# Attention's values as the stationary operand, weight buffers in freed token blocks, and the head gates' sigmoids ahead of the raw gates'

## The chip, the cores and the metric

The kernel runs as one program on the 8 cores of one Trainium2 chip. Each core reads its own copy of the weights and computes one block of 128 of the 1024 tokens. The metric is the device time of the slowest core in microseconds (us). Of each kernel the median of several executions counts.

## What is computed

One layer of a hybrid encoder, in float32. `h` is a modulated RMS norm of `x`. One projection of `h` gives the operands of three token mixers and their gates; each mixer is projected, gated and summed; then come the output projection, a residual, and a gated feed-forward part (FFN).

```python
mod = c_act @ w_ada + b_ada                 # 6 x 1024: shifts, scales, gates
h = rmsnorm(x, norm1_w) * (1 + scale1) + shift1
p = h @ w_in                                # split into the mixers' operands and the gates
o_na  = neighborhood_attention(na_q, na_k, na_v, na_rpb)    # 8 heads of 64, softmax(q k + bias) v
o_gla = gla_branch(...)                     # 4 heads of 128: rmsnorm(o, norm_w) * silu(g)
o_hg  = hgrn2_branch(...)                   # 4 heads of 128: rmsnorm(o, norm_w) * silu(g)
g_na, g_gla, g_hg = split(sigmoid(gates))
merged = g_na * (o_na @ w_proj_na) + g_gla * (o_gla @ w_proj_gla) + g_hg * (o_hg @ w_proj_hgrn)
x = x + gate1 * (merged @ w_out)
h = rmsnorm(x, norm2_w) * (1 + scale2) + shift2
x = x + gate2 * ((silu(h @ w_ffn_gate) * (h @ w_ffn_up)) @ w_ffn_down)
return rmsnorm(x, final_norm_w)
```

## The kernel before

**Pieces.** Every weight comes as a buffer of 128x2048 values (1 MB) in one stream, the list `STREAM`, which SP's queue issues in order. The pieces in that list are numbered: 0 to 13 the keys, values and queries of the two recurrent mixers, 14 and 15 the attention's keys, 16 and 17 its values, 18 and 19 its queries, 20 to 23 the head gates (`g`), 24 to 35 the twelve quarters of the branch gates, 36 to 41 the projections of the branches (two halves of three), 42 to 45 the output projection, 46 to 67 the FFN's gate and up part, 68 to 78 its down part. Between them come the buffers of `w_ada`.

**Split products.** Most products are done as three in fp32r: a value is split into a high part (`HI`, a copy by ScalarE, line 985) and a low part (`LO`, a subtraction by VectorE in the place of the raw buffer, line 543). `high_part` and `low_part` for a later piece are called at places in each engine's program that are worked out ahead (`SPLIT_AT`, `LOW_AT`, `high_ahead`, `low_ahead`); around the attention ScalarE works on the high part of a piece up to three ahead, VectorE on a low part up to two ahead. Each engine runs its own list in order, and semaphores join them. A piece's product on TensorE (line 596) lands in one of three banks in PSUM, and ScalarE or VectorE empties it.

**Buffers.** A planner gives each piece a buffer (`SLOT`) that is free first: four in a ring, and pairs that come free when something else has been used for the last time (`JOINS`): `spread` after piece 17 (in `HS`, the split `h`, around the kernel's own token block), `keys` after the recurrent mixers' output `oa`, `na` after the attention, `bias` after the last gate piece, `gates` after the last projection. SP waits for the last use of the buffer before it issues a load. Since it issues in order, a load that waits holds all behind it. The biases of the eight heads (320 KB each) are loaded in pairs ahead of pieces 21 to 24, the rows of `gate1` and `gate2` (`G1`, `G2`) ahead of piece 29, `xo` ahead of piece 45.

**Attention and what follows.** `attend(k)`, one call on each engine after each of pieces 20 to 29, handles three heads at once. TensorE: the scores of head k into `PG`, the turn (transposition) of the exponents of head k-1 into `PM`, and the values of head k-2 into `PV`, with the turned exponents `NPT` as the stationary operand and `NV` moving, 5 blocks of keys. VectorE adds the bias and takes the maximum; ScalarE takes the exponent with its row sum, and copies the turned exponents from PSUM to one of two `NPT` buffers. After the last head VectorE scales the eight outputs by the inverse sums into `O`. ScalarE turns the head gates `GG` by Silu and the six raw quarters of gates (those computed during the attention) by Sigmoid in one go after piece 29; `head_gates` multiplies `O` by them. After piece 32 (`OT0_AT`) TensorE turns the 8 blocks of the recurrent mixers in `O`, after piece 34 (`OT1_AT`) the 4 blocks of the attention; each is copied as `OTH` by ScalarE (`turn_out`, line 1191) and gets its low part `OTL` by VectorE (`turn_low`, line 1570). Projections follow, with `merge` (lines 1584, 1587) on VectorE, then `MT`, the output projection and `residual` (lines 1596, 1599) on VectorE, whose `X1` TensorE turns (line 749). At piece 42 VectorE first does the low parts of pieces 47 and 48.

Of the kernel before, what the change touches and what calls it, by code (L numbers as in the profile page):

```python
# [6 lines left out]
F32 = mybir.dt.float32  # L7
# [13 lines left out]
RAWS = RING + 10  # L21
SPREAD = (RING, RING + 1)
# [73 lines left out]
def ring_no(p, u):  # L96
# [54 lines left out]

def width_of(p):

    return NLR * KD if p == P_LR else P * KD if PIECES[p]["kind"] == "gk" else COLS
# [14 lines left out]
PM_USES = ([f"kd{c}" for c in range(6)] + ["qt", "oa", "nq", "gt"] + [f"pt{h}" for h in range(8)] + ["ot0", "ot1", "mt0", "mt1"]  # L169
# [19 lines left out]
OT1_AT = OT0_AT + 2  # L189

# [3 lines left out]
CRITICAL = P_NQ + list(range(NA_AT, NA_AT + NA_STEPS)) + [OT0_AT, OT1_AT] + P_PR + P_OUT  # L194
# [24 lines left out]
def build(nc, cvec, prm, cst, xt, xo, stream, lup, bias, nfin, nwb, out):  # L219
    ctx = ExitStack()  # L220
    with ctx:
# [16 lines left out]
        nw_ld = sem("nw_ld")  # L238
# [15 lines left out]
        g_ready, gate_ready, silu_ready, sigm_ready = sem("g_ready"), sem("gate_ready"), sem("silu_ready"), sem("sigm_ready")  # L254
# [3 lines left out]
        max_ready, p_exp, pt_ready, pv_done, ona_ready = (sem("max_ready"), sem("p_exp"), sem("pt_ready"),  # L258
                                                          sem("pv_done"), sem("ona_ready"))
        ot_hi, ot_lo = sem("ot_hi"), sem("ot_lo")  # L260
# [101 lines left out]
        NS = [at(f"NS{k}", wk + k * 3072, [P, NAT]) for k in range(2)]  # L362
        NPT = [at(f"NPT{k}", wk + (2 + k) * 3072, [P, NAT]) for k in range(2)]
        O = at("O", wk + 12288, [P, 12, P])
# [58 lines left out]
        PAIRS = [at(f"PAIR{j}", chunk(15) if j == 7 else chunk(j) + 1024, [P, 2, 256]) for j in range(8)]  # L423
        GATES, GG = PAIRS[0:6], PAIRS[6:8]
        BIAS = [at(f"BIAS{h}", chunk(8 + h) if h < 7 else ss_at, [P, NAT]) for h in range(8)]
# [35 lines left out]
        def _(sp):  # L461
# [3 lines left out]
            for s, e in enumerate(STREAM):  # L465
# [30 lines left out]
                if e == ("w", P_G[1]):  # L496

# [1391 lines left out]
```

## Time and profile before

| | us |
|---|---|
| median of 3 runs | 573.89 (573.49 to 574.19) |
| profiled execution | 573.32 |
| its span, slowest core | 571.5 |
| spans of the 8 cores | 566.6 to 571.5 |
| PE, DVE, ACT, POOL busy | 543.7, 400.2, 321.7, 30.0 |
| DMA | 117.90 MB, mean 206 GB/s |

The times in the profile are from the span's start on the slowest core (core 3). PE is TensorE's matmuls, PEld its weight loads, DVE VectorE, ACT ScalarE, SPq the queue of SyncE that issues the DMAs. L596 is line 596 of the kernel. A bracket at the end of a row of a timeline is the idle time of the engine before it and what ended it. "Issue to landing" is the time of a DMA from its instruction to its semaphore.

### The profile page before, as it was taken

To read this page: it belongs to the slowest core of one execution; us is meant where nothing else is said; L and a number is where in the kernel's file an instruction comes from. 1 tells how busy PE (TensorE), PEld (TensorE's weight loads), DVE (VectorE), ACT (ScalarE), POOL (GpSimd) and SP (SyncE) were. 2 spreads that over 40 slices of the span, in tenths; PEclk is the share of its full clock that TensorE was granted. 3 is DMA by queue.
4 is the path that set the end of the run, shared out by engine and by line. 5 is a ranking of instruction groups with operands and counts; after the bars stand their busy time and mean duration, and the time that the engine had idled before them with its cause. 6 is when DMAs were issued, how large, how long until landed. Compare 5 with 4: busy or idle time off the path is not lost.

```text
span 571.5 us, 9446 instructions; the slowest of 8 cores (566.6 to 571.5 us)
## 1 busy us (share of the span) xinstructions
PE 543.7 (95%) x3774; PEld 478.9 (84%) x3774; DVE 400.2 (70%) x621; ACT 321.7 (56%) x426; POOL 30.0 (5%) x32
## 2 busy tenths in 40 slices
PE   4989999999999999999999999999989988999995
PEld 1368899888877898899999998888988768999995
DVE  3367766799776574587575854755779568999894
ACT  5633443343325652674736346865996268888871
POOL 0000000000000000001456300000000000000000
PEclk9989999999999999999999999999999999999998
DMA  8969896632340705515422129999699999999951
GB/s 239 341 232 246 241 289 190 182 91 67 111 146 2 235 25 154 167 49 164 142 75 75 73 75 271 334 321 328 240 314 282 334 326 329 334 341 318 341 192 38
DMA packets 21939, 117.90 MB, mean 206 GB/s; under 512 B 2168, under 2 KB 6664, under 8 KB 9096
## 3 DMA queue, kind: packets, MB, share of 16 engines
q1 hardware_dynamic: 21896, 117.30, 64.0%
q8 instruction: 30, 0.49, 0.3%
q14 instruction: 13, 0.11, 0.1%
HBM read 116.76 MB, written 0.53 MB: 205 GB/s over the span
## 4 chain that ended last, share of the span: by engine, by line
PE 67%; DVE 12%; ACT 9%; DMA 7%; issue 3%; SPq 1%; ACTq 0%; DVEq 0%
PE BANK L596 44%; DMA RAW<-in_stream 7%; PE PG L615 4%; DVE LO L543 2%; PE PG L772 2%; ACT HI L985 2%; PE PM L759 2%; PE PG L816 2%; DVE XB L1496 2%; PE PG L789 1%; PE BANK L670 1%; DVE PX L1408 1%; PE PG L837 1%; PE BANK L873 1%; PE PV L615 1%
## 5 line engine op out<-in xcount | busy, mean ns | idle before, releaser
L543 DVE TENSOR_TENSOR LO<-RAW,HI 128x2048 fp32r<-128x2048 f32 x72 | 162.1, 2259 | 32.7 <-ACT HI L985 31.2
L596 PE MATMUL BANK<-HI,HS 128*128 128x256 f32 x880 | 162.2, 286 | 2.2 <-DVE LO L543 1.8
L985 ACT ACTIVATE HI<-RAW 128x2048 fp32r<-128x2048 f32 x72 | 136.0, 1893 | 26.3 <-DMA RAW<-in_stream 13.8
L596 PEld LDWEIGHTS BANK<-HI,HS 128*128 128x128 f32 x880 | 137.0, 192 | 4.7 <-DVE LO L543 2.2
L596 PE MATMUL BANK<-LO,HS 128*128 128x256 f32 x440 | 124.4, 283 | 0.0
L596 PE MATMUL BANK<-HS,HI 128*128 128x512 f32 (+1 forms) x384 | 110.5, 366 | 0.0
L596 PEld LDWEIGHTS BANK<-LO,HS 128*128 128x128 f32 x440 | 84.3, 192 | 0.0
L596 PEld LDWEIGHTS BANK<-HS,HI 128*128 128x128 f32 x384 | 69.7, 188 | 10.3 <-issue 0.2
L596 PE MATMUL BANK<-HS,LO 128*128 128x512 f32 (+1 forms) x192 | 69.6, 362 | 0.0
L1339 DVE CUSTOM_DVE_ANT_0 RAW<-RAW,CB 128x1024 f32<-128x1024 f32 x36 | 44.1, 1224 | 26.3 <-DMA RAW<-in_stream 25.2
L596 PE MATMUL BANK<-HI,H2H 128*128 128x256 f32 x168 | 48.6, 290 | 0.4 <-DVE H2L L1612 0.4
L596 PE MATMUL BANK<-HI,H2L 128*128 128x256 f32 x168 | 47.0, 280 | 0.0
L596 PE MATMUL BANK<-LO,H2H 128*128 128x256 f32 x168 | 47.0, 280 | 0.0
L563 POOL TENSOR_TENSOR XB<-PXO 128x384 f32<-128x384 f32 x28 | 29.8, 1094 | 291.6 <-DVE QD L1514 268.4
L596 PEld LDWEIGHTS BANK<-HS,LO 128*128 128x128 f32 x192 | 36.1, 188 | 4.7
L596 PEld LDWEIGHTS BANK<-HI,H2H 128*128 128x128 f32 x168 | 31.7, 189 | 0.8 <-issue 0.8
L596 PEld LDWEIGHTS BANK<-HI,H2L 128*128 128x128 f32 x168 | 31.8, 189 | 0.0
L596 PEld LDWEIGHTS BANK<-LO,H2H 128*128 128x128 f32 x168 | 31.6, 188 | 0.0
L1408 DVE TENSOR_TENSOR_SCAN PX<-FB,CK 128x128 f32<-128x128 f32 x42 | 17.9, 425 | 5.2 <-ACT FB L1146 3.8
L1074 ACT ACTIVATE FB<-BANK 128x512 f32<-128x512 f32 x8 | 4.8, 598 | 29.5 <-PE BANK L596 15.3
L1055 ACT ACTIVATE V<-BANK 128x256 f32<-128x256 f32 x16 | 6.2, 385 | 22.0 <-PE BANK L596 17.1
L1496 DVE TENSOR_TENSOR XB<-XB,K 128x384 f32<-128x384 f32 x14 | 12.1, 865 | 7.7 <-ACT XB L1165 7.5
(293 smaller groups left out, 826.6 us busy)
## 6 DMA issues: line engine op xcount, KB each, us to landing
RAW<-in_stream SPq DMA_DIRECT2D x100, 1024.0 KB, 10.8
XT<-in_xt SPq DMA_DIRECT2D x4, 1024.0 KB, 13.0
BIAS<-in_bias SPq DMA_DIRECT2D x8, 320.0 KB, 8.8
RAW<-in_stream SPq DMA_DIRECT2D x2, 512.0 KB, 5.6
G<-gate_rows SPq DMA_DIRECT2D x2, 512.0 KB, 11.8
CSTG<-in_cst SPq DMA_DIRECT2D x1, 640.0 KB, 6.0
CB<-in_c SPq DMA_DIRECT2D x1, 512.0 KB, 4.2
XO<-in_xo SPq DMA_DIRECT2D x1, 512.0 KB, 11.9
```

The costliest lines, as they stand in the source:

```text
L543: ins = engine.tensor_tensor(part(LO, k, *c), part(RAW, k, *c), high_cols(p, *c).bitcast(F32), ALU.subtract)
L563: tell(engine.tensor_tensor(level_half(l, d, half), v[:, :, :, c], r[:, :, :, c], ALU.subtract), diff_ready[d])
L596: last = pe.matmul(to, l, r, start=(begins and k == 0 and m == 0), stop=(ends and k == n - 1 and m == 2))
L615: last = pe.matmul(to, l[:, t, :], r, start=(t == 0 and m == 0), stop=(t == KF - 1 and m == 2))
L759: last = pe.transpose(PM[:, n * P:(n + 1) * P], src, IDENT)
L772: last = pe.matmul(PG[rows, d * P:(d + 1) * P], KDT[:, n, rows], (VA if d == 0 else V)[:, n, cols], start=(m == 0), stop=(m == len(ns) - 1))
L816: last = pe.matmul(PG[:, lo:hi], NQ[rows, k // 2, :], NK[rows, k // 2, lo:hi], start=True, stop=True)
L985: F(high_cols(p, 0, width), part(RAW, k, 0, width), ACT.Copy).then_inc(hi_done, 1)
L1055: ins = F(V[:, OTHER.index(pos), cols], to[:, 0:256], ACT.Copy)
L1339: step(dve.tensor_tensor_reduce(w, w, CB[:, :], 1.0, 0.0, ALU.mult, ALU.add, MOD[:, to:to + 1]))
L1408: step(dve.tensor_tensor_scan(PX[:, n, 1:], FB[:, pos * P:(pos + 1) * P], ONES, 1.0, ALU.mult, ALU.mult))
L1496: tell(tt(x, x, blocks(m[:, :, :], s)[:, :, :, c], ALU.mult), x_ready)
```

## The change

1. In `attend` on TensorE the values `NV` become the stationary operand (128x64) and the turned exponents move (128 columns). The outputs of two heads go to the two halves of the partitions of `PV`, already turned, and are done in pairs at k = 3, 5, 7 and 9. There are three `NPT` buffers. The inverse sums are spread to 64 columns a head (`RA`), turned by four products with the identity at k = 9 (`rb`), copied by ScalarE to `RB`, and VectorE multiplies `PV` by it and writes the high and low part straight to blocks 8 to 11 of `OTH`, `OTL`. The second turn (`ot1`) is gone.
2. Two buffers more (`early`, from the end of piece 10, one of them until piece 28), in blocks of tokens of `HS` that are no longer read. Gates, head gates and biases move to other places in such blocks (with a stride of a row of `HS`) or in `CB`, `VO` and `SS`. The biases come as heads 0 to 2 ahead of piece 15, 3 and 4 ahead of piece 23, 5 to 7 ahead of piece 25, the store of the gate rows ahead of piece 32, and `G1`, `G2` ahead of piece 36.
3. The head gates: silu(g) is g times sigmoid(g). VectorE multiplies `O` by the raw gates during steps 5 and 6 and by the sigmoids in `SGG` (in place of `NV`, hence the wait for all values) at piece 30. Of the raw gates, ScalarE turns one pair each after pieces 30, 31 and 32.

```diff
-RAWS = RING + 10
-SPREAD = (RING, RING + 1)
+RAWS = RING + 12
+SPREAD = (RING, RING + 1, RING + 10, RING + 11)
...
-         ("gates", P_PR[-1], NP)]
+         ("gates", P_PR[-1], NP), ("early", P_GV1, P_GATE[-1])]
...
+UNTIL[RING + 10] = P_GATE[4]
...
+BIAS_IN = ((0, 1, 2), (3, 4), (5, 6, 7))
+BIAS_AT = [next(e for e in STREAM if SLOT[e] == k) for k in (RING + 11, RING, RING + 2)]
...
+        raw_place += [hs_at + 6 * P * 4, hs_at + 8 * T * 4 + 6 * P * 4]
...
-        NPT = [at(f"NPT{k}", wk + (2 + k) * 3072, [P, NAT]) for k in range(2)]
-        O = at("O", wk + 12288, [P, 12, P])
+        NS = [at(f"NS{k}", wk + k * 2560, [P, NAT]) for k in range(2)]
+        NPT = [at(f"NPT{k}", wk + (2 + k) * 2560, [P, NAT]) for k in range(3)]
+        O = at("O", wk + 14336, [P, 8, P])
+        RA = at("RA", wk + 18432, [P, 8, 64])
+        RB = at("RB", wk + 20480, [P, HALF])
+        SGG = at("SGG", wk + 38912, [P, 2, HALF])
...
+                    if name == "early":
+                        sp.wait_ge(unit_done, UNITS_TO[P_GV1])
...
                     if name == "na":
-                        sp.wait_ge(pv_done, 8)
+                        sp.wait_ge(pv_done, 4)
...
-                if e == ("w", P_G[1]):
-                    sp.wait_ge(unit_done, UNITS_TO[LAST_HS])
...
-                if e[0] == "w" and P_G[1] <= e[1] < P_G[1] + 4:
-                    j = e[1] - P_G[1]
-                    if j == 3:
-                        sp.wait_ge(pm_done, PM_AT["oa"] + 1)
-                    for h in (2 * j, 2 * j + 1):
-                        sp.dma_start(BIAS[h][:, :], bias[h]).then_inc(x_bias_ld[j], 16)
...
+                if e == BIAS_AT[0]:
+                    sp.wait_ge(unit_done, UNITS_TO[P_GV1])
+                if e == BIAS_AT[1]:
+                    sp.wait_ge(unit_done, UNITS_TO[LAST_HS])
+                    sp.wait_ge(ada_used, NADA - len(ADA_PE))
+                if e == BIAS_AT[2]:
+                    sp.wait_ge(pm_done, PM_AT["oa"] + 1)
+                if e in BIAS_AT:
+                    for h in BIAS_IN[BIAS_AT.index(e)]:
+                        sp.dma_start(BIAS[h], bias[h].rearrange("p (a b) -> p a b", b=P)).then_inc(na_ld[BIAS_AT.index(e)], 16)
+                if e == ("w", P_GATE[8]):
...
-                if e == ("w", P_GATE[5]):
+                if e == ("w", P_PR[0]):
                     sp.wait_ge(gt_st, 16)
-                    sp.wait_ge(pm_done, PM_AT["oa"] + 1)
+                    sp.wait_ge(max_ready, 6)
                     for g, dst in ((0, G1[:, :]), (1, G2[:, :])):
                         src = gates_dr[g:g + 1].rearrange("g k p -> g (k p)").to_broadcast([P, D])
                         sp.dma_start(dst, src).then_inc(gb_ld, 16)
...
                         pe.wait_ge(ot_lo, 1)
                     if p == P_PR[2]:
-                        pe.wait_ge(ot_lo, 2)
+                        pe.wait_ge(na_lo, 1)
...
+                if k == 9:
+                    take_pm("rb")
+                    pe.wait_ge(ra_ready, 1)
+                    for j in range(4):
+                        last = pe.matmul(PM[:, j * P:(j + 1) * P], RA[:, 2 * j:2 * j + 2, :].rearrange("p a b -> p (a b)"), IDENT,
+                                         start=True, stop=True)
+                    last.then_inc(pm_done, 1)
+                if k >= 3 and k % 2:
+                    j = (k - 3) // 2
+                    pe.wait_ge(pt_ready, 2 * j + 2)
                     for n in range(5):
-                        last = pe.matmul(PV[:, h * 64:(h + 1) * 64], NPT[h % 2][:, n * P:(n + 1) * P],
-                                         NV[:, n, h * 64:(h + 1) * 64], start=(n == 0), stop=(n == 4))
+                        for i in range(2):
+                            h = 2 * j + i
+                            last = pe.matmul(PV[ROWS[i], j * P:(j + 1) * P], NV[:, n, h * 64:(h + 1) * 64],
+                                             NPT[h % 3][:, n * P:(n + 1) * P], start=(n == 0), stop=(n == 4))
                     last.then_inc(pv_done, 1)
...
-                if p == OT1_AT:
-                    pe.wait_ge(ona_ready, 8)
-                    turn("ot1", [O[:, n, :] for n in range(8, 12)])
...
+                    if pc["i"] == 0:
+                        act.wait_ge(max_ready, 3)
...
+                    if k >= 4:
+                        act.wait_ge(pv_done, (k - 4) // 2 + 1)
+                    turned(f"pt{k - 1}", NPT[(k - 1) % 3][:, :], pt_ready)
+                    act.sem_inc(pm_free, 1)
+                if k == 9:
+                    turned("rb", RB[:, :], rb_ready)
...
+                    act.wait_ge(pv_done, 4)
                     for j in range(2):
-                        own(act, F(GG[j][:, :, :], GG[j][:, :, :], ACT.Silu), silu_ready)
-                    for j in range(GATES_RAW // 2):
-                        own(act, F(GATES[j][:, :, :], GATES[j][:, :, :], ACT.Sigmoid), sigm_ready)
+                        own(act, F(SGG[:, j, :].rearrange("p (a b) -> p a b", b=256), GG[j][:, :, :], ACT.Sigmoid), head_sigm)
+                if NA_AT + NA_STEPS <= p < NA_AT + NA_STEPS + GATES_RAW // 2:
+                    j = p - NA_AT - NA_STEPS
+                    own(act, F(GATES[j][:, :, :], GATES[j][:, :, :], ACT.Sigmoid), sigm_ready)
...
-                if p == OT1_AT:
-                    turn_out("ot1", 4, OTH[:, 8:12, :], ot_hi)
...
+            head = lambda j: O[:, 4 * j:4 * j + 4, :].rearrange("p (a c) b -> p a (c b)", c=2)
+            def head_values(j):
+                dve.wait_ge(g_ready, 4)
+                step(tt(head(j), head(j), GG[j][:, :, :], ALU.mult))
             def head_gates():
-                dve.wait_ge(silu_ready, 2)
                 for j in range(2):
-                    o = O[:, 4 * j:4 * j + 4, :].rearrange("p (a c) b -> p a (c b)", c=2)
-                    ins = tt(o, o, GG[j][:, :, :], ALU.mult)
+                    dve.wait_ge(head_sigm, j + 1)
+                    ins = tt(head(j), head(j), SGG[:, j, :].rearrange("p (a b) -> p a b", b=256), ALU.mult)
                     own(dve, ins, dve_step if j == 0 else o_ready)
...
+                    for j, heads in enumerate(BIAS_IN):
+                        if k == heads[0]:
+                            dve.wait_ge(na_ld[j], 16 * len(heads))
...
-                if k == 9:
+                if k == 8:
                     dve.wait_ge(p_exp, 8)
                     step(dve.reciprocal(SM[:, 24:32], SM[:, 24:32]))
-                    dve.wait_ge(pv_done, 8)
-                    for h in range(8):
-                        o = O[:, 8 + h // 2, (h % 2) * 64:(h % 2) * 64 + 64]
-                        own(dve, ts(o, PV[:, h * 64:(h + 1) * 64], SM[:, 24 + h:25 + h], None, ALU.mult), ona_ready)
+                    own(dve, dve.tensor_copy(RA[:, :, :], SM[:, 24:32].rearrange("p (h o) -> p h o", o=1).to_broadcast([P, 8, 64])), ra_ready)
+                if k == 9:
+                    dve.wait_ge(rb_ready, 1)
+                    dve.wait_ge(pv_done, 4)
+                    o = lambda ap: ap.rearrange("p (a b) -> p a b", b=P)
+                    step(tt(RB[:, :], RB[:, :], PV[:, :], ALU.mult))
+                    step(dve.tensor_copy(OTH[:, 8:12, :], o(RB[:, :])))
+                    tt(OTL[:, 8:12, :], o(RB[:, :]), OTH[:, 8:12, :].bitcast(F32), ALU.subtract).then_inc(na_lo, 1)
...
-                if p == NA_AT + NA_STEPS - 1:
+                if p in (NA_AT + 5, NA_AT + 6):
+                    head_values(p - NA_AT - 5)
+                if p == NA_AT + NA_STEPS:
                     head_gates()
                 if p == OT0_AT:
                     turn_low("ot0", 8, OTH[:, 0:8, :], OTL[:, 0:8, :], ot_hi, 1, ot_lo)
-                if p == OT1_AT:
-                    turn_low("ot1", 4, OTH[:, 8:12, :], OTL[:, 8:12, :], ot_hi, 2, ot_lo)
```

## Rows read from the trace of the kernel before

**Rows 1.** The page: spans of the cores, busy time of each engine.
```profile
span 571.5 us, 9446 instructions; the slowest of 8 cores (566.6 to 571.5 us)
...
PE 543.7 (95%) x3774; PEld 478.9 (84%) x3774; DVE 400.2 (70%) x621; ACT 321.7 (56%) x426; POOL 30.0 (5%) x32
```

**Rows 2.** Windows: length, busy us of PE, PEld, DVE, ACT, POOL, clock, DMA share, GB/s.
```profile
400.00:420.00 20.00, 19.23 (x165) 19.03 (x163) 15.61 (x20) 18.49 (x20) 0.00 (x0) 1.00 0.77 262
440.00:480.00 40.00, 36.86 (x214) 30.90 (x213) 25.32 (x41) 19.27 (x38) 0.00 (x0) 1.00 1.00 327
480.00:552.00 72.00, 70.94 (x573) 69.01 (x572) 68.68 (x69) 61.81 (x71) 0.00 (x0) 1.00 0.97 330
```

**Rows 3.** Timeline of ACT, 400 to 429: start, length, instruction, [idle before].
```profile
400.53 0.83 ACT L1172 ACTIVATE NS<-NS,SM 128x640 f32<-128x640 f32 x1 [1.95 <-DVE SM L1558]
...
409.68 1.28 ACT L1257 ACT_TABLE_LOAD   x1
...
422.58 1.02 ACT L1191 ACTIVATE OTH<-PM 128x1024 fp32r<-128x1024 f32 x1
...
428.30 0.60 ACT L1191 ACTIVATE OTH<-PM 128x512 fp32r<-128x512 f32 x1
```

**Rows 4.** Timeline of DVE, 423 to 430.
```profile
423.64 1.23 DVE L1570 TENSOR_TENSOR OTL<-PM,OTH 128x1024 fp32r<-128x1024 f32 x1 [1.48 <-ACT OTH L1191]
425.01 4.49 DVE L543 TENSOR_TENSOR LO<-RAW,HI 128x2048 fp32r<-128x2048 f32 x2
429.42 0.68 DVE L1570 TENSOR_TENSOR OTL<-PM,OTH 128x512 fp32r<-128x512 f32 x1
```

**Rows 5.** Timeline of PE: one head's values, the second turn, and the gaps.
```profile
370.05 1.23 PE L825 MATMUL PV<-NV,NPT 128*128 128x64 f32 x10
371.09 0.48 PE L596 MATMUL BANK<-HI,HS 128*128 128x256 f32 x2
...
425.76 0.60 PE L759 MATMUL PM<-CK,O 128*128 128x128 f32 x4
...
427.36 0.50 PE L596 MATMUL BANK<-HI,HS 128*128 128x256 f32 x2 [1.00 <-DVE LO L543]
...
445.37 0.50 PE L596 MATMUL BANK<-HI,OTH 128*128 128x512 f32 x1 [0.27 <-DVE LO L543]
...
456.23 5.45 PE L627 MATMUL BANK<-RAW,MT 128*128 128x256 f32 x24 [0.44 <-ACT MT L1191]
...
463.70 0.63 PE L749 MATMUL PM<-CK,X 128*128 128x128 f32 x4 [2.02 <-DVE X L1599]
```

**Rows 6.** Timeline of ACT: high halves of pieces 47 and 48.
```profile
453.78 1.91 ACT L985 ACTIVATE HI<-RAW 128x2048 fp32r<-128x2048 f32 x1 [8.04 <-DMA RAW<-in_stream]
...
456.73 1.92 ACT L985 ACTIVATE HI<-RAW 128x2048 fp32r<-128x2048 f32 x1 [0.55 <-DMA RAW<-in_stream]
```

**Rows 7.** Timeline of PE, 215 to 220: states of the last key tile.
```profile
216.86 0.88 PE L772 MATMUL PG<-VA,KDT 128*64 128x128 f32 x12 [0.61 <-ACTq L1057]
217.53 1.73 PE L772 MATMUL PG<-V,KDT 128*64 128x128 f32 x28
```

**Rows 8.** SP's load of piece 43 with its time to landing.
```profile
L532 SPq DMA_DIRECT2D RAW<-in_stream x1: 328/328/328, 430.5 to 430.5; - x1
DMA to landing us min/median/max: 8.0/8.0/8.0
```

**Rows 9.** SP's load of piece 14 (at 257.6) with its time to landing; ACT's high half of it.
```profile
DMA to landing us min/median/max: 6.0/6.0/6.0
...
263.62 1.92 ACT L985 ACTIVATE HI<-RAW 128x2048 fp32r<-128x2048 f32 x1 [2.65 <-PE BANK L596]
```

**Rows 10.** SP's load of piece 78, the last, with its landing; its high half.
```profile
L532 SPq DMA_DIRECT2D RAW<-in_stream x1: 328/328/328, 537.6 to 537.6; - x1
DMA to landing us min/median/max: 15.1/15.1/15.1
...
554.51 1.92 ACT L985 ACTIVATE HI<-RAW 128x2048 fp32r<-128x2048 f32 x1 [0.84 <-PE PV L615]
```

More of the change, by code:

```diff
@@ L168 @@
            + [f"s{h}" for h in range(8)] + ["rb2", "dn"])
-PM_USES = ([f"kd{c}" for c in range(6)] + ["qt", "oa", "nq", "gt"] + [f"pt{h}" for h in range(8)] + ["ot0", "ot1", "mt0", "mt1"]
+PM_USES = ([f"kd{c}" for c in range(6)] + ["qt", "oa", "nq", "gt"] + [f"pt{h}" for h in range(8)] + ["rb", "ot0", "mt0", "mt1"]
            + ["xt"] + [f"ut{i}" for i in range(KF)])
@@ L188 @@
 GATES_RAW = NA_AT + NA_STEPS - P_GATE[0]
-OT1_AT = OT0_AT + 2
 MIDWAY = P_HGV[1:] + P_F[0:1] + [P_GV0, P_GV1, P_NV[1]]
-CRITICAL = P_NQ + list(range(NA_AT, NA_AT + NA_STEPS)) + [OT0_AT, OT1_AT] + P_PR + P_OUT
+CRITICAL = P_NQ + list(range(NA_AT, NA_AT + NA_STEPS)) + [OT0_AT] + P_PR + P_OUT
 def high_ahead(p):
@@ L237, in build @@
         first_lo, rstd1, xs_ready, sum_done, sum_read = sem("first_lo"), sem("rstd1"), sem("xs_ready"), sem("sum_done"), sem("sum_read")
-        nw_ld = sem("nw_ld")
+        nw_ld, na_ld = sem("nw_ld"), [sem(f"na_ld{k}") for k in range(len(BIAS_IN))]
         x_bias_ld = [sem(f"x_bias_ld{k}") for k in range(4)]
@@ L419, in build @@
         FAR = CK[:, CK_FAR:CK_FAR + NOTH * 8].rearrange("p (b c) -> p b c", c=8)
-        PAIRS = [at(f"PAIR{j}", chunk(15) if j == 7 else chunk(j) + 1024, [P, 2, 256]) for j in range(8)]
-        GATES, GG = PAIRS[0:6], PAIRS[6:8]
-        BIAS = [at(f"BIAS{h}", chunk(8 + h) if h < 7 else ss_at, [P, NAT]) for h in range(8)]
+        token = lambda j, b: hs_at + j * T * 4 + b * P * 4
+        GATES = [at(f"GATE{j}", token(2 * (j % 3), 1 if j < 3 else 6), [P, 2, T])[:, :, 0:256] for j in range(6)]
+        GG = [at(f"GG{j}", token(*((8, 4), (6, 1))[j]), [P, 2, T])[:, :, 0:256] for j in range(2)]
+        BIAS = [at(f"BIAS{h}", token(*((0, 0), (5, 0), (10, 0), (11, 4))[h]), [P, 5, T])[:, :, 0:P] for h in range(4)]
+        BIAS += [at(f"BIAS{4 + h}", o, [P, 5, P])[:, :, :] for h, o in enumerate((cb_at, vo_at, ss_at, ss_at + NAT * 4))]
         NW = at("NW", q_at + 4096, [P, 2, P])
@@ L1174, in attend @@
                 if 1 <= k <= 8:
-                    if k >= 3:
-                        act.wait_ge(pv_done, k - 2)
-                    turned(f"pt{k - 1}", NPT[(k - 1) % 2][:, :], pt_ready)
+                    if k >= 4:
[4 more added lines that the diff above has]
+                    turned("rb", RB[:, :], rb_ready)
                     act.sem_inc(pm_free, 1)
@@ L1554, in attend @@
                     m = k % 2
-                    step(dve.tensor_tensor_reduce(NS[m][:, :], PG[:, 0:NAT], BIAS[k][:, :], 1.0, -3.0e38, ALU.add, ALU.max,
+                    tiles = lambda ap: ap.rearrange("p (a b) -> p a b", b=P)
+                    step(dve.tensor_tensor_reduce(tiles(NS[m][:, :]), tiles(PG[:, 0:NAT]), BIAS[k], 1.0, -3.0e38, ALU.add, ALU.max,
                                                   SM[:, 16 + m:17 + m]))
@@ L1583, in merge @@
                 mg = MG[:, 4 * half:4 * half + 4, :].rearrange("p a b -> p (a b)")
-                step(tt(mg if b == 0 else TM[:, :], bank(p, 0)[:, :], GATES[2 * b + half].rearrange("p a b -> p (a b)"), ALU.mult))
+                pair = lambda ap: ap.rearrange("p (a b) -> p a b", b=256)
+                step(tt(pair(mg if b == 0 else TM[:, :]), pair(bank(p, 0)[:, :]), GATES[2 * b + half], ALU.mult))
                 dve.sem_inc(bank_free[ring_no(p, 0) % NBANK], 1)
```

17 lines of the change are left out of this document (5 added, 12 removed).

## The prediction

> **What bounds the kernel now.** I read the page's busy times first, then the windows, then each engine's timeline around the attention, then the chain of work that ended last. TensorE is busy 95% of the span [rows 1], so outside the start only a few named gaps can be won without removing PE work. The windows say where: PE lacks 0.77 us of 400 to 420 and 3.14 us of 440 to 480, while the 16 DMA engines stand at a share of 0.77 in the first, 1.00 in the second and 0.97 from there to 552 [rows 2]. The reader should see three different limits in a row.
>
> Up to 399 PE itself is the limit: each step of the attention is a gate piece (24 products), a head's scores, its turned scores and its values, without a gap. From 400 to 427 ScalarE (ACT) is: the chain of waits runs over it from the eighth head's exponent at 400.53 to the copy of the turned `O` at 422.58 [rows 3], then over VectorE (DVE), with the low half of that copy at 423.64 and the low half of piece 35 from 425.01 [rows 4]. PE, which had turned the attention's part at 425.76, idles 1.00 us and starts piece 35 at 427.36 [rows 5]. Its other gaps are the 0.77, also before a low half, 0.27 before piece 41 at 445.37, 0.44 at 456.23 for `MT`, and 2.02 at 463.70 for `X1` [rows 5]. That last one is the third limit, the weight stream: ACT waits 8.04 us for the load of piece 47, the first of the FFN that is split, and starts piece 48's high half at 456.73, as it lands [rows 6]; the low halves of both stand on DVE ahead of the residual sums.
>
> **The change, part by part.** (1) Values. Before, a head is 10 records (5 key blocks, two passes), from 370.05 to the next product at 371.09 [rows 5]: 1.04 us, 8.3 us for eight. After there are still 80, but each loads 64 columns and moves 128, and two heads alternate between the halves of the output partitions. The kernel already has exactly that form: the 40 state products of the last key tile run from 216.86 to 219.26 [rows 7], 60 ns each. A pair of heads is then 1.2 us, all four 4.8. The bounds are no gain (104 ns each, the old row) and 60 ns; I take 60, since the form is the same.
> The Trainium skill, TensorE: Matmul & The Clock Gate, section Back-to-back issue gap, has about 81 ns for a load and a product of 128 columns in a stream; by it the 80 would be an estimated 6.5 us. The row decides.
>
> (2) Up to the eighth head's scores PE did the values of five heads (5.2 us) and now does two pairs (2.4 us), so these scores come 2.8 us earlier. ACT follows, as it idles 1.95 us before that exponent [rows 3]. The third `NPT` buffer keeps the pairing free of waits: each buffer that is rewritten was read a step or more before.
>
> (3) ACT's stretch, which sets the end here. Removed: one table load, 1.28 at 409.68 [rows 3], since the head gates now use the sigmoid as the gates do. Added: the copy of `RB`, at the price of the 128x512 copy at 428.30, 0.60 [rows 3], with its wait 0.7. The two head sigmoids cost what the two silus did; the three raw sigmoids are only spread, still ahead of the copy of `O`. That copy comes 2.8 + 1.3 - 0.7 = 3.4 us earlier.
> The Trainium skill, ScalarE: Activation LUTs, section Table sets: the hidden batching unit, prices a load at about 2.7 us; the rows have 1.28, and by its figure another 1.4 us would go.
>
> (4) DVE's low halves of `O` and of piece 35 end 4.8 us after that copy's start, as before [rows 3 to 5], so piece 35 starts at 424.0. PE would like to come sooner. It saves 3.5 (values), 0.77 (the low half of piece 32 no longer queues behind the head gates) and 0.6 (the second turn [rows 5]), and pays 0.9 for `RB`'s four products, eight records at the old 0.104: it is ready at 426.36 - 4.0 = 422.4. Its gap before piece 35 grows from 1.00 to some 1.6. Of PE's 4.0 + 1.00 only 3.4 reach the end.
>
> (5) Covered edits. DVE's reciprocal and copy to `RA`, together under 0.9 (0.2, and at most the 0.68 below), follow the eighth exponent by a high half and a low half of piece 30. That exponent starts at 400.53 - 2.8 = 397.7 and takes 0.9, the turned copy 0.8, the high half 1.9 and the low half 2.3, so they are done near 404.6, just as PE has done piece 29. No gap is expected, and one up to 1 us would be absorbed by (4). If it ran later still, the values would too, and ACT, which now waits for all of them before the head sigmoids, would pass it on one for one. DVE's two products with the raw gates, 0.7 each like any of 512 columns from two operands (0.68 at 429.42 [rows 4]), go into steps in which it waits for scores. Three operations on `RB` replace eight scalings and the second `turn_low`. That one, at 429.42, lay between low halves of the projections; without it the 0.27 goes.
>
> (6) The stream. I worked the planner's buffer table through. Two more buffers are free after piece 10, so a gate piece waits for the piece nine before it and not eight. Pieces 19 to 22 and three of the eight biases leave the crowded stretch that begins at 342, and the loads of `G1` and `G2` move behind, into the stretch of share 0.77 [rows 2]. From piece 43 on both kernels wait for the same event, the end of piece 35, now 3.4 us earlier at 427.1, but with nothing queued ahead. The load then took 8.0 us and landed at 438.6 [rows 8]; an undisturbed one took 6.0 [rows 9], so it lands at 433.1, 5.5 us earlier, and the next ones likewise. The load of piece 47 waited for piece 39 and waits now for piece 37 only, so it adds no hole. The low halves of pieces 47 and 48 are done near 455, where PE needs the first residual. So the 2.02 goes, and the 0.44 too, since ACT no longer does the high half of 453.78 [rows 6] right before the copy of `MT`. The margin is under 1 us.
>
> (7) Tail. The stream is full from there to 552. The last buffer landed 15.1 us after 537.6, at 552.7, and its high half started at 554.51 [rows 10]: 1.8 us of margin. PE gains 6.1 and the stream 5.5, so 1.2 is left and the FFN keeps PE's pace.
>
> Sum: 3.4 + 0.27 + 0.44 + 2.02 = 6.1 us. The profiled execution took 573.32, its span of 571.5 [rows 1] and 1.8 around it: 567.2. The median of the runs, 573.89, is 0.57 above, so 567.8. A core that has none of the last two terms gains 3.7 alone, and it would set the end only if its span is over 569.1; the cores lie from 566.6 to 571.5 [rows 1].
>
> **The rivals.**
> A, the up weights still land late, or the tail turns to the pace of the stream. For it: a share of 1.00 from 440 on and margins of 1.2 us and less. Then 2.46 stays or comes back: 570.2.
> B, the values gain nothing. Then the eighth scores come only 1.0 us earlier (values of five heads before, four after) and not 2.8: 569.6. Against it stand rows 7, the same form at 60 ns.
> The Trainium skill, TensorE: Matmul & The Clock Gate, section The mechanism, lets a load overlap products in flight only where the row group differs, and here the pairs differ in columns alone; by that rule rival B holds. The 60 ns speak against it.
> C, ACT's stretch doesn't bind, and PE's own work counts: 4.0 + 1.00 + 0.27 + 2.46 = 7.7, so 566.1.
> D, slower. Piece 14's high half starts at 263.62, as its load lands [rows 9], and right behind it ACT frees the banks of pieces 11 and 12 and copies the queries. Now three biases, in rows of 512 bytes on the chip's side, are queued between the loads of pieces 14 and 15. If each of them cost the 6.0 us of a load by itself [rows 9], and their 3 us at the stream's pace are taken off, piece 15 lands some 15 us later and ACT, in order, holds the query chain: 567.8 + 15 = 583. It decides from 6 us over their pace; at their pace piece 15 lands at 269.8, which is when ACT comes to it.
> E, a new wait of about 6 us in SP's queue takes all back: no change. Its new waits (mod columns used, piece 17, the `oa` products, six maxima) are past when it reaches them by my table.
>
> **How the numbers follow.** Forecast 0.62, A 0.14, B 0.08, C 0.08, D 0.04, E 0.04. About 0.2% (1.1 us) is what a measurement can tell from no change. The forecast's own spread is 566.5 to 569.0; with A, B and C in, 565.5 to 571.0 holds the time 8 times in 10 and more, less what D and E and a badly sized term leave out. Faster: 0.91 (forecast, A, B, C, less 0.01 where A and B meet), same 0.04, slower 0.05.
>
> **What would show it.** Right: 20 records a pair in about 1.2 us; one table load ahead of the head sigmoids; piece 35 starting near 424 after a PE gap of 1 to 2 us; no PE wait for `X1` or `MT`; the high halves of pieces 47 and 48 waiting for their loads under 1 us. Wrong: an ACT wait for a load at 264 to 275 longer than 1 us means D; PE waits in the last 20 us behind a landing mean A; a gapless ACT that ends with no PE wait before piece 35 means C.

## The result, and the profile after

The changed kernel takes 571.43 us (median of 4 runs, 570.81 to 571.93), the kernel before it on the same chip 574.04 (4 runs, 573.49 to 574.63). The ratio is 0.9954, with a 95% interval of 0.9937 to 0.9971: 2.6 us faster, where 6.1 were forecast, and 0.4 us above the end of the range. A second timing beside the last experiments gave 0.9974 (0.9955 to 0.9993). In some executions of the experiments below, of either kernel, the cores of a die ran at a lower clock and took 2% longer or more: the ratios leave these out, the medians given beside them do not.

First the spans of the cores in the profiled execution of the kernel after, with the mean granted clock.

```profile
core 0: 562.7 us, clock 0.999
core 1: 569.4 us, clock 0.991
core 2: 567.8 us, clock 0.997
core 3: 563.1 us, clock 0.999
core 4: 566.8 us, clock 0.998
core 5: 562.3 us, clock 0.998
core 6: 562.4 us, clock 0.998
core 7: 567.5 us, clock 0.995
```

Four cores end near 562.6 us, four between 566.8 and 569.4, and of each pair (0 and 1, 2 and 3, and so on) one belongs to either group. Before, the spans lay from 566.6 to 571.5 [rows 1]. Which core of a pair leads changes from run to run. Averaged over the pairs and the compared runs of the second timing, the leading core went from 567.8 to 563.5, the lagging one from 570.6 to 568.7. The forecast of 6.1 us was for the slowest core. The leading cores, with 4.3 us, come closest to it.

The page of the kernel after (it shows core 1, the slowest) answers to [rows 1]:

```profile
span 569.4 us, 9456 instructions; the slowest of 8 cores (562.3 to 569.4 us)
...
PE 542.4 (95%) x3778; PEld 475.6 (84%) x3778; DVE 401.8 (71%) x618; ACT 320.5 (56%) x425; POOL 30.8 (5%) x32
```

TensorE on core 1 around the attention and the residual (columns as in [rows 5], to which it answers):

```profile
397.82 1.31 PE L849 MATMUL PV<-NPT,NV 128*64 128x128 f32 x20
399.06 0.51 PE L611 MATMUL BANK<-HI,HS 128*128 128x256 f32 x2
...
405.45 1.05 PE L840 MATMUL PM<-CK,RA 128*128 128x128 f32 x8
406.43 1.31 PE L849 MATMUL PV<-NPT,NV 128*64 128x128 f32 x20
407.68 0.50 PE L611 MATMUL BANK<-HI,HS 128*128 128x256 f32 x2
...
424.57 0.51 PE L611 MATMUL BANK<-HI,HS 128*128 128x256 f32 x2 [1.39 <-DVE LO L558]
...
452.42 5.45 PE L642 MATMUL BANK<-RAW,MT 128*128 128x256 f32 x24
459.95 0.63 PE L764 MATMUL PM<-CK,X 128*128 128x128 f32 x4 [2.08 <-DVE X L1637]
460.41 3.33 PE L642 MATMUL PV<-RAW,MT 128*128 128x256 f32 x8
```

A pair of heads now takes 1.24 us (397.82 to 399.06). The gap before piece 35 is 1.39, the 0.27 before piece 41 and the 0.44 before the output projection's records are gone. But the wait for `X1` stands at 2.08 us, where it was 2.02 [rows 5], and the eight records behind it take 3.33 us. On core 3 the same eight take 1.89.

ScalarE on core 1, answering to [rows 3] and [rows 6]:

```profile
398.40 0.83 ACT L1195 ACTIVATE NS<-NS,SM 128x640 f32<-128x640 f32 x1 [0.82 <-DVE SM L1591]
...
407.56 0.60 ACT L1177 ACTIVATE RB<-PM 128x512 f32<-128x512 f32 x1
408.26 1.28 ACT L1284 ACT_TABLE_LOAD   x1
409.56 1.30 ACT L1284 ACTIVATE SGG<-GG 128x512 f32<-128x512 f32 x2
...
419.79 1.02 ACT L1217 ACTIVATE OTH<-PM 128x1024 fp32r<-128x1024 f32 x1
...
449.97 1.91 ACT L1006 ACTIVATE HI<-RAW 128x2048 fp32r<-128x2048 f32 x1 [7.16 <-DMA RAW<-in_stream]
451.79 0.58 ACT L1217 ACTIVATE MT<-PM 128x512 f32<-128x512 f32 x1
452.98 1.91 ACT L1006 ACTIVATE HI<-RAW 128x2048 fp32r<-128x2048 f32 x1 [0.61 <-DMA RAW<-in_stream]
```

The eighth exponent to the copy of `O` is 21.39 us (22.05 before): the expected 0.6 less. Further down, ScalarE waits 7.16 us for piece 47 and starts piece 48 as it lands, just as before.

VectorE on core 1 from there: two low halves, two short operations for the shift, then the first of the four residual sums (L1634, L1637).

```profile
451.98 2.29 DVE L558 TENSOR_TENSOR LO<-RAW,HI 128x2048 fp32r<-128x2048 f32 x1 [5.38 <-ACT HI L1006]
454.92 2.29 DVE L558 TENSOR_TENSOR LO<-RAW,HI 128x2048 fp32r<-128x2048 f32 x1 [0.65 <-ACT HI L1006]
...
457.77 0.42 DVE L1634 TENSOR_TENSOR X<-BANK,G 128x256 f32<-128x256 f32 x1
458.35 0.43 DVE L1637 TENSOR_TENSOR X<-X,XO 128x256 f32<-128x256 f32 x1
```

And on core 3, the other group:

```profile
447.05 2.29 DVE L558 TENSOR_TENSOR LO<-RAW,HI 128x2048 fp32r<-128x2048 f32 x1 [3.51 <-ACT HI L1006]
449.93 2.29 DVE L558 TENSOR_TENSOR LO<-RAW,HI 128x2048 fp32r<-128x2048 f32 x1 [0.59 <-ACT HI L1006]
...
452.79 0.42 DVE L1634 TENSOR_TENSOR X<-BANK,G 128x256 f32<-128x256 f32 x1
```

The chain is the same on both. On core 3 it ends 5 us earlier, with PE's products only 3.1 us earlier (projections done at 441.9 and 445.0), so there the wait is 0.52. The load of piece 47 on core 1, issued at 433.3, and on core 3, issued at 430.3, each with its time to landing:

```profile
DMA to landing us min/median/max: 16.6/16.6/16.6
```

```profile
DMA to landing us min/median/max: 14.7/14.7/14.7
```

Windows of core 1 (columns as in [rows 2]). The first three are its stretches; the last three cut out the place of the wait.

```profile
400.00:420.00 20.00, 20.00 (x179) 19.71 (x178) 15.61 (x13) 18.74 (x21) 0.00 (x0) 1.00 0.90 296
440.00:480.00 40.00, 36.15 (x210) 30.53 (x208) 23.95 (x41) 21.27 (x41) 0.00 (x0) 0.96 0.99 317
480.00:552.00 72.00, 72.00 (x578) 70.12 (x579) 68.24 (x67) 61.36 (x68) 0.00 (x0) 1.00 0.94 323
455.00:460.00 5.00, 2.92 (x15) 2.26 (x14) 4.57 (x8) 2.53 (x4) 0.00 (x0) 1.00 1.00 365
460.00:465.00 5.00, 5.00 (x20) 3.84 (x24) 1.75 (x6) 2.13 (x9) 0.00 (x0) 0.66 1.04 347
465.00:470.00 5.00, 4.69 (x36) 3.45 (x28) 2.48 (x8) 3.37 (x13) 0.00 (x0) 1.00 0.97 243
```

From 400 to 420 nothing is missing any more, as forecast. Right after the wait the granted clock falls (mean 0.66 from 460 to 465, so part of it lies at the lower of the two levels, 1.2 and 2.4 GHz), and the eight records there take 3.33 us. The transfers stand at a share of 1.00 there, as before.

Laid side by side from event to event, core 3 of before (the slowest there) and core 1 of after (the slowest here):

| stretch | before | after | difference |
|---|---|---|---|
| start to first scores of the attention | 358.9 | 359.5 | +0.6 |
| to the end of the projections | 89.5 | 85.5 | -4.0 |
| to the turn of `X1` | 15.3 | 14.9 | -0.4 |
| to the first product of the FFN | 8.5 | 10.2 | +1.7 |
| to the end | 99.3 | 99.3 | 0.0 |
| span | 571.5 | 569.4 | -2.1 |

The 4.0 us up to the projections' end are gained on all eight cores (within 0.1 us between them). In this part of the kernel the clock falls on core 1 alone: on the other seven the stretch from the turn of `X1` to the FFN takes 8.5 us, as on all eight before. What is missing lies in two places behind it, and, smaller, ahead of it.

### The profile page after: what moved, and what is told of

It reads as the page before. It is cut to its first block, busy times and chain, and to the rows that moved or that the text cites. A ratio compares the mean times of both kernels' runs of the same rounds, so it can differ in the third digit from the quotient of the medians.

```text
span 569.4 us, 9456 instructions; the slowest of 8 cores (562.3 to 569.4 us)
## 1 busy us (share of the span) xinstructions
PE 542.4 (95%) x3778; PEld 475.6 (84%) x3778; DVE 401.8 (71%) x618; ACT 320.5 (56%) x425; POOL 30.8 (5%) x32
## 4 chain that ended last, share of the span: by engine, by line
PE 65%; DVE 12%; ACT 9%; DMA 9%; issue 3%; SPq 1%; ACTq 0%; DVEq 0%
PE BANK L611 43%; DMA RAW<-in_stream 9%; PE PG L630 4%; DVE LO L558 3%; ACT HI L1006 3%; PE PM L774 2%; PE PG L787 2%; PE PG L831 2%; DVE XB L1522 2%; PE PG L804 1%; PE BANK L685 1%; PE PG L861 1%; DVE PX L1434 1%; PE BANK L897 1%; PE PV L630 1%
## 5 line engine op out<-in xcount | busy, mean ns | idle before, releaser
L1095 ACT ACTIVATE FB<-BANK 128x512 f32<-128x512 f32 x8 | 4.8, 598 | 29.8 <-PE BANK L611 15.3
L1130 ACT ACTIVATE NV<-BANK 128x256 f32<-128x256 f32 x10 | 3.8, 385 | 21.0 <-PE BANK L611 20.8
```

## The experiments

The ratios are to the kernel before, timed on the same chip among them; an interval is a 95% one. The experiments are named by what they do. "Theory 1" in the expectations is the prediction's account. Theory P, formed after the first four runs, is: on the lagging core of each pair pieces 47 and 48 land too late, and both low halves stand on VectorE ahead of the first `X1`.

**Values alone** (e1): part 1 of the change, with gates and buffers as before.

```diff
-                        last = pe.matmul(PV[:, h * 64:(h + 1) * 64], NPT[h % 2][:, n * P:(n + 1) * P],
-                                         NV[:, n, h * 64:(h + 1) * 64], start=(n == 0), stop=(n == 4))
+                            last = pe.matmul(PV[ROWS[i], j * P:(j + 1) * P], NV[:, n, h * 64:(h + 1) * 64],
+                                             NPT[h % 3][:, n * P:(n + 1) * P], start=(n == 0), stop=(n == 4))
```

> Only the attention's values are turned around (pairs of heads, RA/RB, no second turn); buffers and head gates are those of before. Theory 1 (each term as predicted up to the last projection, then the weight stream decides on the core of a pair that lags): first score to last score 2.7 us shorter on all cores, the projections end some 2.8 us earlier, but the loads of pieces 47 and 48 come when they came, so that the wait for X1 grows by about as much on the cores that have one: 573.5 (573.0 to 574.0). Rival (the stream is not what decides, the gain passes through): 571.2.

Measured: ratio 0.9972 (0.9951 to 0.9992), median 572.67 against 574.67. The first to the last scores take 37.7 us instead of 40.5, from there to the projections 31.8 instead of 31.0, the projections 17.4 instead of 18.1. The wait for `X1` is 1.2 to 2.5 us on all cores. So the attention became shorter as expected, and the wait grew as theory 1 has it. The time decides nothing: 573.5 of theory 1 and 571.2 of its rival are ratios of 0.9991 and 0.9951 to 574.04, and both lie at the ends of the interval.

**Buffers alone** (e2): part 2, with the values and the gates' sigmoids as before.

```diff
-RAWS = RING + 10
+RAWS = RING + 12
...
+         ("gates", P_PR[-1], NP), ("early", P_GV1, P_GATE[-1])]
```

> Only the buffers, places of the gates and biases and the order of their loads are changed. Theory 1: no change before the projections' end; pieces 47 and 48 land 3 to 6 us earlier and the wait for X1 goes on every core, as PE has not become earlier: 572.0 (571.5 to 572.8). Rival (two cores that share the memory's pace: the one that lags gets nothing from deeper buffers): the wait for X1 stays near 2 us on one core of each pair and the time is 574.0.

Measured: 1.0022 (1.0008 to 1.0036), a little slower. The gap between the cores of a pair grew from 3.0 us to 4.6 on average: the leading core ended 0.8 us earlier, the lagging one 0.7 later. Theory 1, with its 572.0, is refuted; its rival, with the wait left on one core of each pair, comes closest (1.9, 2.5, 2.1 and 1.3 us on the lagging cores, 0 to 0.9 on the leading ones). From the first state product to the turn of the recurrent mixers' queries two lagging cores took 147.6 and 146.8 us, against 144.7 to 145.7 in the kernel before. Before the high half of piece 14 ScalarE stood idle for 4.1 to 5.0 us on the four lagging cores and 2.4 to 2.6 on the leading ones, where it was 1.3 to 2.7 in the kernel before. That fits a deeper queue of loads which serves the core that is ahead; the runs don't show it as the cause.

**Gates alone** (e3): part 3.

```diff
-                        own(act, F(GG[j][:, :, :], GG[j][:, :, :], ACT.Silu), silu_ready)
+                        own(act, F(SGG[:, j, :].rearrange("p (a b) -> p a b", b=256), GG[j][:, :, :], ACT.Sigmoid), head_sigm)
```

> Only the head gates' sigmoid in place of the silu, the products with the raw gates ahead, and the raw gates' sigmoids one after each piece. Theory 1: one table load of 1.28 us less in ScalarE's stretch, piece 35 some 1.3 us earlier, then taken back by the wait for X1 on the lagging cores: 573.7. Rival (gain passes through): 572.7.

Measured: 0.9989 (0.9966 to 1.0012). In its trace the last scores to the projections take 29.6 us instead of 31.0, so the 1.3 us of the table load are there; in the time, 0.75 us of median can't be told from nothing, nor theory 1 from its rival.

**Low halves of pieces 47 and 48 on GpSimd** (e4), otherwise as after:

```diff
+            for p in P_UP[1:3]:
+                low_part(pool, p)
...
-                    if low_split(low):
+                    if low_split(low) and low not in P_UP[1:3]:
                         low_part(dve, low)
```

> The changed kernel, with the low halves of pieces 47 and 48 done by GpSimd, which is idle there, and not by VectorE ahead of the residual sums. Theory 1 (the changed kernel loses on one core of each pair because these two low halves, late with their loads, stand ahead of the residual on VectorE): the wait for X1 goes to under 0.3 us on all 8 cores, with it a drop of TensorE's clock behind it, and the slowest core gains 2 us or more against the changed kernel: 568.8 (567.5 to 569.6). Rival (the lag of those cores is made in the first 125 us alone and stays): 571.3.

Measured: 1.0004 (0.9981 to 1.0026), 5 us slower than expected, with the wait for `X1` at 2.1 to 3.7 us on all cores. VectorE on core 7, in order of time:

```profile
454.70 0.42 DVE L1636 TENSOR_TENSOR X<-BANK,G 128x256 f32<-128x256 f32 x1 [7.61 <-PE BANK L644]
455.27 1.69 DVE L1639 TENSOR_TENSOR X<-X,XO 128x256 f32<-128x256 f32 x1
457.00 0.43 DVE L1636 TENSOR_TENSOR X<-BANK,G 128x256 f32<-128x256 f32 x1
457.57 4.05 DVE L1639 TENSOR_TENSOR X<-X,XO 128x256 f32<-128x256 f32 x1
461.65 0.42 DVE L1636 TENSOR_TENSOR X<-BANK,G 128x256 f32<-128x256 f32 x1
```

and GpSimd there:

```profile
452.15 9.18 POOL L558 TENSOR_TENSOR LO<-RAW,HI 128x2048 fp32r<-128x2048 f32 x2 [129.84 <-ACT HI L1008]
```

VectorE came to the sums 3 us sooner than on core 1 of after, as meant. But the additions of two operands from SBUF then took 1.69 and 4.05 us instead of 0.43: they ended at 456.96 and 461.62, 0.3 us after GpSimd's two subtractions (456.68 and 461.33). The products with one operand in PSUM kept their 0.42. The Trainium skill, SBUF — State Buffer, section SBUF: two separate sides, has it that GpSimd and a VectorE operation with two inputs in SBUF hold one port pair as a lock, and the later one blocks fully. This trace agrees, with the 1.69 and 4.05 us. The move replaced one wait by another, so it decided nothing about theory P. The next one did.

**Low half of piece 48 later** (e5), otherwise as after: VectorE has 1.5 to 3 us idle between the third and the fourth residual sum, and the low half goes there.

```diff
-                    if low_split(low):
+                    if low_split(low) and low != P_UP[2]:
                         low_part(dve, low)
...
+                if p == P_OUT[2]:
+                    low_part(dve, P_UP[2])
                 if p in P_OUT[:-1]:
                     continue
```

> The changed kernel with one step moved: the low half of weight piece 48 is taken on VectorE behind the third of the four additions of X1 (where VectorE waits 1.6 us for TensorE in any case), no longer ahead of all four. Theory P (the load of pieces 47 and 48 lands late on one core of each pair, and both low halves stand ahead of the first X1): on the lagging cores the first sum of X1 comes 2.3 us earlier, the wait of the turn of X1 falls from 1.8 to 2.8 us to under 0.5 us, the fall of TensorE's clock that follows it on some cores goes too; the fourth sum comes 0.3 to 0.7 us later. Median 569.3 us against 571.4 us of the changed kernel, ratio to the kernel before 0.991 to 0.993. Rival T (the stream of the tail sets the end on the lagging core, so time won ahead of the up pieces is waited for behind them): wait gone, end the same, 571.4 us.

Measured: 0.9919 (0.9901 to 0.9936), as theory P has it, 567.85 us against 572.11: 4.3 us faster than before, where the change without the move had ratios of 0.9954 and 0.9974. VectorE on its slowest core, 2:

```profile
449.86 2.29 DVE L558 TENSOR_TENSOR LO<-RAW,HI 128x2048 fp32r<-128x2048 f32 x1 [4.04 <-ACT HI L1006]
...
453.36 0.42 DVE L1634 TENSOR_TENSOR X<-BANK,G 128x256 f32<-128x256 f32 x1 [0.69 <-PE BANK L642]
...
457.84 2.29 DVE L558 TENSOR_TENSOR LO<-RAW,HI 128x2048 fp32r<-128x2048 f32 x1
460.05 0.41 DVE L1634 TENSOR_TENSOR X<-PV,G 128x256 f32<-128x256 f32 x1
```

TensorE's waits there from 440 to 500 (engine, line, what it waited for: us in total, times, longest):

```profile
PE PM L774 <- DVE UL L1607: 1.1, 1, 1.1
PE BANK L611 <- DVE H2L L1650: 0.4, 1, 0.4
PE PM L764 <- DVE X L1637: 0.2, 1, 0.2
```

Now VectorE waits for TensorE at the first residual and no longer the reverse; 0.0 us at the turn of `X1` on all eight cores, 0.2 at the fourth sum. From the projections' end to that turn it is 12.3 to 12.9 us (12.4 on core 2), where it was 14.9 on core 1 of after, and from the turn to the FFN 8.9, where it was 10.2 there and 8.5 on the cores without a fall of the clock. Against core 1 of after that is 2.5 + 1.3 = 3.8 us. Rival T falls: on core 2 the tail took 99.3 us as before, and 99.3 to 99.9 on the eight cores, where after has 99.2 to 99.7.

**Three biases later** (e6), otherwise as after, ahead of piece 20 and not 15:

```diff
-BIAS_AT = [next(e for e in STREAM if SLOT[e] == k) for k in (RING + 11, RING, RING + 2)]
+BIAS_AT = [("w", P_G[0])] + [next(e for e in STREAM if SLOT[e] == k) for k in (RING, RING + 2)]
```

> The changed kernel with the loads of the first three bias blocks issued ahead of piece 20 (some 45 us later, in a stretch where the queues are idle) and no longer ahead of piece 15. Theory B (the biases' rows of 512 bytes delay pieces 15 and 16 on the lagging core of each pair): from the first state product to the turn of the queries at most 145.9 us on all cores (146.2 and 146.4 on two cores of the changed kernel, 144.6 to 145.4 on the other six), the lagging cores 0.5 to 1.0 us earlier from there, median 570.7 us against 571.4. Rival W (the burst of weight loads alone makes the lag, the biases nothing): 571.4 us, the stretch stays at 146 to 147 us on some cores.

Measured: 0.9956 (0.9941 to 0.9972), 569.88 us, no difference to after (the 570.7 of theory B, 0.9942, is just inside the interval, so the time alone doesn't settle it). The stretch to the turn of the queries was 144.7 to 147.2 us, over 145.9 on three cores. Theory B falls: it isn't the biases that hold a lagging core up there. They do delay piece 15, as is told below under rival D.

**Both moves** (e7), the edits of e5 and e6 together.

> Both moves at once: low half of piece 48 behind the third addition of X1, first three biases ahead of piece 20. If the two are independent the gains add: 568.6 us (2.1 and 0.7 us off 571.4). If only one of them holds, the value of that one alone; if neither, 571.4 us.

Measured: 0.9913 (0.9897 to 0.9928), 567.12 us. That can't be told from e5 alone; it fits "only one of them holds". The 568.6 for both, a ratio of 0.9905, is inside the interval too, so the time alone leaves that open.

**Values and gates without the buffers** (e8): after, with `RAWS`, `JOINS` and the places and loads of the biases and gates of before.

```diff
-RAWS = RING + 12
+RAWS = RING + 10
...
-         ("gates", P_PR[-1], NP), ("early", P_GV1, P_GATE[-1])]
+         ("gates", P_PR[-1], NP)]
```

> The changed kernel with the buffers of the kernel before: the values' products and the gates' sigmoids changed, the pieces' slots and the biases' loads as before. By the prediction the new buffers take away the 2.46 us of waits for X1 and MT, so this kernel would be 2.0 to 2.5 us slower than the changed one: 573.5 to 574. By theory P the buffers bring the leading core of a pair forward and the lagging one nothing, so the slowest core gains only by values and gates, 2.0 and 0.7 us as measured alone: 571.4 us, the same as the changed kernel.

Measured: 0.9954 (0.9937 to 0.9971), the ratio of the whole change in its first timing (0.9974 in the second). The prediction's price for the buffers, 2.0 to 2.5 us, is refuted for the slowest core. All eight cores wait for `X1`, 1.0 to 2.2 us; with the buffers it is four cores that wait 0.3 to 0.5 and four that wait 1.8 to 2.8 (0.7 to 1.3 and 1.9 to 2.1 in e11). The metric sees the second kind only.

**The same with the low half of piece 48 later** (e9):

> The buffers of the kernel before, the values' products and the gates' sigmoids changed, and the low half of piece 48 behind the third addition of X1. It asks what the new buffers are worth once the wait for X1 is gone. By the prediction's step on the stream they still take away the gap of 0.27 and the wait for MT of 0.44 us, so this kernel would be 0.7 us slower than the changed kernel with the same move: ratio to the kernel before 0.993 against 0.9919. By theory P they give nothing to the slowest core: 0.991 to 0.992, wait of the turn of X1 under 0.3 us on all cores.

Measured: 0.9896 (0.9876 to 0.9917), 567.66 us against 573.36, wait for the turn of `X1` 0.0 on all cores. Its edits are those of e8 and e5. The prediction's 0.993 lies outside the interval, theory P's 0.991 inside. So the buffers bring nothing once the wait is gone either. That they cost something in this setting isn't shown, since the interval overlaps that of e5.

**The kernel before with that one move** (e10), the edit of e5 in it:

> The kernel before with that one move alone. If the wait of the turn of X1 (0 to 2.0 us there, 2.0 on the core of the rows) is a cost by itself, it goes and the rest stays: 1.5 to 2.0 us less, ratio 0.9965 to 0.9974. If the wait covers something else that is late on the slowest core (the stream of the tail, or the lag of its start), the gain is under 0.5 us, ratio 0.999 or more.

Measured: 0.9966 (0.9952 to 0.9979), 571.8 us, 1.6 us faster: what stood as a PE wait of 2.02 us in [rows 5] is worth about that, less the 0.4 us by which the stretch from the turn of `X1` to the FFN is longer with the move (8.9 against 8.5). It is as much as the values' new form alone brings.

**After once more** (e11), no edit.

> The changed kernel itself once more, beside these on one chip, so that the moves are read against it and not against a median of another chip. Ratio to the kernel before 0.9954 as in its first timing, and in each pair of cores one ends 3 to 6 us behind the other.

Measured: 0.9974 (0.9955 to 0.9993), within the noise of the first timing; gap within a pair 5.2 us on average, 2.8 in the kernel before beside it.

## Why the prediction was wrong, step by step

(1) Values. Right. 60 ns a record was forecast; the pair takes 1.24 us for 20, 62 ns. Rival B is out. The Trainium skill, TensorE: Matmul & The Clock Gate, section The mechanism, has a load overlap products in flight only where the row group differs, and these differ in columns alone; the trace, with 62 ns a record where the old form took 104, does not agree.

(2) Right. The scores of eight heads take 37.7 us instead of 40.5, 2.8 less, on all eight cores of after and with the values changed alone (e1).

(3) Right. One table load of 1.28 is gone and `RB`'s copy of 0.60 has come: 0.66 us less from the eighth exponent to the copy of `O`. e3 shows the first alone (29.6 against 31.0), e1 the second (31.8).

(4) and (5) Right. PE's gap before piece 35 was to be 1.6 and is 1.39. No gap at `RA`: its copy ends at 405.05, PE takes it at 405.45. The 0.27 is gone. Up to the projections' end 3.4 + 0.27 = 3.7 us were forecast and 4.0 measured, on every core. So ACT's stretch does bind, and rival C is out: PE idles before piece 35.

(6) The stream. This is the step that failed: "The low halves of pieces 47 and 48 are done near 455, where PE needs the first residual. So the 2.02 goes, and the 0.44 too". The 0.44 went. The 2.02 didn't: it was 2.08 on the slowest core and 1.8 to 2.8 on all four lagging ones. Two things were wrong in the step.

First, its own numbers leave a wait. In the kernel before, the first residual sum starts right behind the low half of piece 48 and two short operations:

```profile
458.68 2.29 DVE L543 TENSOR_TENSOR LO<-RAW,HI 128x2048 fp32r<-128x2048 f32 x1 [0.59 <-ACT HI L985]
...
461.53 0.42 DVE L1596 TENSOR_TENSOR X<-BANK,G 128x256 f32<-128x256 f32 x1
```

So `X1` can come no more than the stream's 5.5 us earlier, while TensorE was to come 3.4 + 0.27 + 0.44 = 4.1 us earlier. That takes 1.4 off the 2.02 and leaves 0.6, which the sum put at nothing. The leading cores show about that: 0.3 to 0.5.

Second, on the lagging cores the loads were not 5.5 us earlier. Piece 43 was issued at 427.7 on core 1 and not at 427.1, and took 6.7 us and not 6.0: it landed 4.2 us before its time in the kernel before. Piece 47 landed 3.9 us earlier (453.8 to 449.9). The first half of `X1` was there 3.75 us earlier (463.70 to 459.95) where the step has 5.5, and TensorE stood ready for it at 457.87, 0.3 later than forecast: 0.6 + 1.75 - 0.3 is the 2.08. The 6.0 us of a load had been taken from one core at one quiet place; piece 43 took 5.2 to 5.7 us on the leading cores and 6.4 to 7.1 on the lagging ones.

The sign of this step, waits of ScalarE for pieces 47 and 48 under 1 us, failed for piece 47 on every core (4.8 us at least, 7.16 on core 1). By the step's own numbers it would have been about 6: 8.04 less 5.5, plus the 3.7 by which ScalarE comes earlier.

Its consequence was rival A, "the up weights still land late": 570.2 with a chance of 0.14. It came true, on half the cores. On top of it came a price that no term had. Behind the wait TensorE's granted clock fell on core 1 (0.66 from 460 to 465) and the stretch to the FFN took 10.2 us, not 8.5. It did so on no core of e5, e7, e9 and e10, where that wait is gone. Elsewhere the cores with a fall had waited 2.03 to 3.71 us, but other cores that had waited as long (up to 3.72) had none, nor had any of the eight before, with waits up to 2.02. So no row of before held this price, and on which core it comes is not explained. Together: 569.4 of span against 565.4 forecast is 4.0, made of 2.06 for the waits (2.46 forecast, 0.4 come), 1.7 for the clock and 0.6 for a later start, less the 0.3 by which the middle was better than its sum.

(7) Tail. Right that it doesn't bind: 99.3 us from the FFN's start to the end on both cores, and when e5 took 3.8 us more out ahead of it, it stayed so: 99.3 us on core 2 there as well.

The forecast also took core 3 of before as the one that sets the end after. Spans fall in two groups, and the sum should have been made for the core that gains least. The prediction named that core, the one "that has none of the last two terms", and asked for its span to be over 569.1; it took the spread of 566.6 to 571.5 [rows 1] for a spread of cores and not for a pattern of pairs.

Rival D's mechanism was there, at a small size. On the kernel after, ScalarE waits for the load of piece 15 behind the three biases, 2.7 to 3.9 us on the four lagging cores and 0.8 to 1.8 on the others, where the kernel before waits on no core. Core 1:

```profile
273.04 1.92 ACT L1006 ACTIVATE HI<-RAW 128x2048 fp32r<-128x2048 f32 x1 [3.05 <-DMA RAW<-in_stream]
```

That is over the 1 us that was to mean D. In e6, with the biases elsewhere, this wait is gone on all cores, but the lagging cores still take 145.2 to 147.2 us to the turn of the queries (145.0 to 146.3 on those of after). So it cost the path nothing that was measured, and the 1 to 3 us by which some lagging cores are later there with the new buffers (e2) don't come from the biases. Rival E is out: SP issued piece 43 at 427.7, right behind the end of piece 35.

What stays open is why one core of a pair lags. The Trainium skill, Trainium Architecture — The Big Picture, section The hierarchy (trn2), has two neighbouring cores share one memory stack (0 and 1, 2 and 3, and so on); that the two of a pair slow each other would be an argument from it. The runs fit this: one core of each pair in either group, and a gap that grows with deeper queues (3.0 to 4.6 us in e2). No experiment took load off the memory, so the cause of the lag was argued and not shown. Nor do the runs show why a lagging core is already some 2 to 3 us late at the first scores (358.5 to 359.5 on the lagging cores of after, 356.2 to 356.7 on the leading ones). What was shown is that the wait for `X1` on the lagging cores, and the fall of the clock behind it, make up most of the missing time: without them the changed kernel has 0.9919 (0.9901 to 0.9936, e5), where it had 0.9954 and 0.9974, and the forecast was a ratio of 567.8 / 573.89 = 0.9894. The last 0.0025 is outside that interval; 0.4 us of it is what the move itself costs. The kernel without the new buffers reaches 0.9896 (e9), but that is another kernel than the one that was forecast.

## What to carry to other kernels

When a term of a sum hangs on a landing, look at that landing on all cores before pricing it: here the new buffers helped the leading half and the metric saw none of it. And compare both sides of a wait: it goes only if what is waited for comes earlier than the engine that waits does by at least the length of the wait. A wait of TensorE for VectorE is first a question of order on VectorE; moving one 2.3 us subtraction behind three residual sums brought more than two new buffers. And a part of a change that only helps the leading core of a pair may widen the gap and cost the lagging one time (e2).

## What the runs showed that was not expected

An addition of VectorE with both operands in SBUF stretched from 0.43 to 4.05 us beside a GpSimd subtraction (e4). On some cores a PE wait of 2.03 us or more was followed by a fall of the granted clock that cost 1.7 us more. A low half placed in an idle stretch of VectorE cost the path 0.4 us instead of the 2.3 it takes.
